# MLA latents and rope tables kept in DRAM between the two head-half passes of a hybrid decoder layer

**Trace summary.** How to read it: one execution, slowest core, us unless ns; L and a number is a source line. 1 busy time by engine, 2 the same in 40 slices (tenths; PEclk the granted TensorE clock), 3 DMA queues, 4 the chain that set the end, 5 groups by cost and what they waited for, 6 DMA issues and landing times.

```text
span 2981.3 us, 28342 instructions; the slowest of 8 cores (2959.0 to 2981.3 us)
## 1 busy us (share of the span) xinstructions
PE 1914.6 (64%) x7688; PEld 764.5 (26%) x7688; DVE 931.6 (31%) x1412; ACT 1164.3 (39%) x1866; POOL 448.6 (15%) x575
## 2 busy tenths in 40 slices
PE   1657777777425556566552555565675759797979
PEld 0223333333101212122220122221221214343434
DVE  0334444444513433433212333323324011111111
ACT  1336566667512426264451242342632712112120
POOL 2110101000031212112012121121110212111120
PEclk9667998989857778787875677787877959898989
DMA  5431311100240000000014202011010853101000
GB/s 103 146 127 43 112 44 57 57 1 1 49 36 28 15 29 15 29 15 1 1 44 42 42 22 78 22 43 50 22 42 15 113 129 69 50 15 43 22 36 29
DMA packets 74409, 136.54 MB, mean 46 GB/s; under 512 B 31472, under 2 KB 49136, under 8 KB 69648
## 3 DMA queue, kind: packets, MB, share of 16 engines
q1 hardware_dynamic: 24528, 106.39, 10.3%
q0 software_dynamic: 49728, 28.34, 7.7%
HBM read 128.71 MB, written 34.34 MB: 55 GB/s over the span
## 4 chain that ended last, share of the span: by engine, by line
PE 47%; ACT 15%; DMA 11%; issue 10%; DVE 10%; POOL 6%; ACTq 0%; SPq 0%; DVEq 0%; POOLq 0%
PE ps L431 11%; PE pp L431 8%; PE ps L1213 8%; PE ps L546 5%; PE pp L534 5%; ACT arena L602 5%; PE ps L565 3%; DMA arena<-w_in 3%; DMA arena<-w_uq 2%; POOL arena L1096 2%; PE ps L1117 2%; ACT arena L469 2%; DMA arena<-xo 2%; PE ps L724 1%; DVE arena L775 1%
## 5 line engine op out<-in xcount | busy, mean ns | idle before, releaser
L431 PE MATMUL ps<-arena 128*128 128x512 bf16 x1472 | 479.5, 471 | 308.7 <-POOL arena L1009 122.6
L602 ACT ACTIVATE arena<-pp 128x1024 bf16<-128x1024 f32 (+3 forms) x640 | 496.1, 818 | 131.8 <-PE pp L534 106.8
L534 PE MATMUL pp<-arena 128*128 128x512 bf16 (+1 forms) x1216 | 344.5, 365 | 150.5 <-ACT arena L602 149.2
L546 PE MATMUL ps<-arena 128*65 128x512 bf16 (+1 forms) x1216 | 338.4, 358 | 108.3 <-POOL arena L1096 40.9
L431 PEld LDWEIGHTS ps<-arena 128*128 128x128 bf16 x1472 | 160.3, 114 | 556.2 <-issue 473.4
L775 DVE TENSOR_TENSOR arena<-arena 128x512 bf16<-128x512 bf16 (+3 forms) x320 | 168.6, 542 | 224.5 <-ACT arena L602 223.5
L431 PE MATMUL pp<-arena 128*128 128x512 bf16 x1024 | 232.1, 391 | 6.2 <-DVE arena L403 6.2
L455 ACT ACTIVATE arena<-ps 128x512 bf16<-128x512 f32 (+1 forms) x144 | 85.2, 594 | 383.8 <-PE ps L431 382.7
L1213 PE MATMUL ps<-arena 128*128 128x512 bf16 x1024 | 226.6, 385 | 9.3 <-POOL arena L1205 6.2
L546 PEld LDWEIGHTS ps<-arena 128*65 128x65 bf16 x1216 | 122.1, 117 | 314.9 <-issue 269.8
L384 ACT ACTIVATE arena<-arena 128x1024 bf16<-128x1024 f32 x64 | 67.4, 1053 | 327.9 <-DMA arena<-h1s 250.5
(11 more groups left out here) (98 smaller groups left out, 1915.3 us busy)
## 6 DMA issues: line engine op xcount, KB each, us to landing
arena<-xnTs SPq DMA_DIRECT2D x24, 1024.0 KB, 5.0
arena<-xf SPq DMA_DIRECT2D x32, 512.0 KB, 5.1
arena<-xo SPq DMA_DIRECT2D x32, 512.0 KB, 4.3
arena<-w_ff POOLq DMA_DIRECT2D x16, 1024.0 KB, 36.2
xnTs<-arena SPq DMA_DIRECT2D x12, 1024.0 KB, 4.7
h1s<-arena SPq DMA_DIRECT2D x16, 512.0 KB, 2.9
arena<-h1s SPq DMA_DIRECT2D x16, 512.0 KB, 5.8
out<-arena SPq DMA_DIRECT2D x16, 512.0 KB, 2.8
```

What stands on the lines that cost most here:

```text
L431: R.mm([(lambda e, k=k: e.matmul(o, lhsT=W3[:, k, c0:c0 + ncol], rhs=xnT3[:, k, 0:n], start=(k == 0), stop=(k == nk - 1))) for k in range( ...
L534: R.mm([lambda e, o=o, kT=kT, q=q: e.matmul(o, lhsT=kT, rhs=q, start=True, stop=True)], reads=[KB, h["QB"]], writes=[SPB[pr]])
L546: R.mm([lambda e, oo=oo, v=v, pv=pv, k=k, nun=nun: e.matmul(oo, lhsT=v, rhs=pv, start=(k == 0), stop=(k == nun - 1))], reads=[VB, PBj], wr ...
L602: R.op("act", lambda e, src=src, pv3=pv3: e.activation(out=pv3, in_=src, func=AF.Exp, scale=scale), reads=[SPB[pr]], writes=[PBj])
```

**Starting point.**

| what | value |
|---|---|
| time, median of 3 runs | 2983.27 us (2982.41 to 2987.15) |
| the profiled execution's own time, and its span | 2982.84 us, 2981.3 us |
| PE busy / PE weight load | 64% / 26% of the span |
| DVE, ACT, POOL busy | 31%, 39%, 15% |
| PE busy, granted clock, 797 to 1546 us (first pass B) | 419.83 us, 0.74 |
| PE busy, granted clock, 1793 to 1985 us (in the second pass B) | 116.58 us, 0.79 |

**Reference program.**

```python
xn = rms_norm(x, norm_mix_g)
proj = einsum('bsd,de->bse', xn, w_in)
qa, ka, va, c_q, c_kv, k_rope = split(proj, cuts)      # c_q 768, c_kv 256, k_rope 32 columns
...                                                    # head group A: dilated attention
qb = einsum('bsr,re->bse', rms_norm(c_q, cq_norm_g), w_uq)      # 8 heads x 96
kv = einsum('bsr,re->bse', rms_norm(c_kv, ckv_norm_g), w_ukv)   # 8 heads x (64 + 64)
kb = concat([k_nope, k_rope broadcast to all heads])
qb, kb = rms_norm(qb, qnorm_b_g), rms_norm(kb, knorm_b_g)
# the 32 rope columns of qb and kb are rotated by the positions
out_b = causal_block_attention(qb, kb, vb)             # dense causal softmax
h = h + einsum('bse,ed->bsd', concat([out_a, out_b]), w_o)
h = h + square(relu(rms_norm(h) @ w_ff1)) @ w_ff2
```

**Change tried.** The first pass B now stores in DRAM what does not depend on the heads: for each key/value step the normalised latent (ckvs), the rotated, not yet scaled key (krgs) and the squares of the unrotated one (sqks); for each query step the two rope tables (trqs) and the normalised latent (cqs). The second pass loads these and no longer loads the columns of w_in, loads xnTs, prepares sine and cosine, or computes the latents, the tables and the shared key. All new transfers are issued by SyncE, into the same single buffers that the computation filled before.

```diff
--- before.py
+++ after.py
@@ -207,6 +207,11 @@
     h1s = nc.dram_tensor("h1s", [NOWN, D], F32, kind="Internal").ap()
     uscr = nc.dram_tensor("uscr", [8, 128, LU], BF16, kind="Internal").ap()
     xnTs = nc.dram_tensor("xnTs", [12, 128, 8 * 512], BF16, kind="Internal").ap()
+    cqs = nc.dram_tensor("cqs", [4, 128, 6 * 512], BF16, kind="Internal").ap()
+    ckvs = nc.dram_tensor("ckvs", [8, 128, 2 * 512], BF16, kind="Internal").ap()
+    krgs = nc.dram_tensor("krgs", [8, 64, 512], F32, kind="Internal").ap()
+    sqks = nc.dram_tensor("sqks", [8, 64, 512], BF16, kind="Internal").ap()
+    trqs = nc.dram_tensor("trqs", [4, 2, 48, 512], F32, kind="Internal").ap()
     dump_out = {}
 
     import contextlib
@@ -806,6 +811,11 @@
         H1S = [Buf(f"h1s{i}") for i in range(16)]
         PHC = {}
         W1B = [Buf(f"W1_{g}") for g in range(8)]
+        CQS = [Buf(f"cqs{i}") for i in range(4)]
+        CKVS = [Buf(f"ckvs{i}") for i in range(8)]
+        KRGS = [Buf(f"krgs{i}") for i in range(8)]
+        SQKS = [Buf(f"sqks{i}") for i in range(8)]
+        TRQS = [Buf(f"trqs{i}") for i in range(4)]
 
         def pass_B(hh):
             A.top = workB_base
@@ -870,12 +880,13 @@
             VBB = [Buf(f"Vb{k}") for k in range(32)]
             AB = AttnBufs()
 
-            for g in range(2):
-                R.dma("pool", Wc3[:, :, g * 512:(g + 1) * 512],
-                      w_in[:, 1536 + g * 512:1536 + (g + 1) * 512].rearrange("(k p) c -> p k c", p=128), writes=[WCB])
-            R.op("pool", lambda e: e.memset(Wc3[:, :, 1024:1152], 0.0), writes=[WCB])
-            R.dma("pool", Wc3[:, :, 1024:1040], w_in[:, 2560:2576].rearrange("(k p) c -> p k c", p=128), writes=[WCB])
-            R.dma("pool", Wc3[:, :, 1056:1072], w_in[:, 2576:2592].rearrange("(k p) c -> p k c", p=128), writes=[WCB])
+            if hh == 0:
+                for g in range(2):
+                    R.dma("pool", Wc3[:, :, g * 512:(g + 1) * 512],
+                          w_in[:, 1536 + g * 512:1536 + (g + 1) * 512].rearrange("(k p) c -> p k c", p=128), writes=[WCB])
+                R.op("pool", lambda e: e.memset(Wc3[:, :, 1024:1152], 0.0), writes=[WCB])
+                R.dma("pool", Wc3[:, :, 1024:1040], w_in[:, 2560:2576].rearrange("(k p) c -> p k c", p=128), writes=[WCB])
+                R.dma("pool", Wc3[:, :, 1056:1072], w_in[:, 2576:2592].rearrange("(k p) c -> p k c", p=128), writes=[WCB])
             skv = w_ukv[:, hh * 512:(hh + 1) * 512].rearrange("(k p) (h t d) -> p k h t d", p=128, t=2, d=64)
             Wuk4 = Wuk.rearrange("p (k h d) -> p k h d", k=2, h=4, d=128)
             Wuv4 = Wuv.rearrange("p (k h d) -> p k h d", k=2, h=4, d=64)
@@ -913,11 +924,12 @@
             tt_ = tmp_pool[0]
             pti = qg[:, 0:NBK].bitcast(I32)
             ptf = krg[:, 0:NBK]
-            R.dma("sp", pti, postm_d, writes=PREP)
-            R.op("dve", lambda e: e.tensor_copy(out=ptf, in_=pti), reads=PREP, writes=PREP)
-            R.op("dve", lambda e: e.tensor_tensor(out=r3(ang, 16), in0=ptf.unsqueeze(2).to_broadcast([128, NBK, 16]),
-                                                  in1=invf_row.unsqueeze(1).to_broadcast([128, NBK, 16]), op=ALU.mult),
-                 reads=PREP + [CONST], writes=PREP)
+            if hh == 0:
+                R.dma("sp", pti, postm_d, writes=PREP)
+                R.op("dve", lambda e: e.tensor_copy(out=ptf, in_=pti), reads=PREP, writes=PREP)
+                R.op("dve", lambda e: e.tensor_tensor(out=r3(ang, 16), in0=ptf.unsqueeze(2).to_broadcast([128, NBK, 16]),
+                                                      in1=invf_row.unsqueeze(1).to_broadcast([128, NBK, 16]), op=ALU.mult),
+                     reads=PREP + [CONST], writes=PREP)
 
             def reduce_and_sin(shift, dst):
                 W = PREP
@@ -943,8 +955,9 @@
                 R.op("dve", lambda e: e.tensor_scalar(out=rr, in0=rr, scalar1=-PI, scalar2=PI,
                                                       op0=ALU.max, op1=ALU.min), reads=W, writes=W)
                 R.op("act", lambda e: e.activation(out=dst, in_=rr, func=AF.Sin), reads=W, writes=[TM])
-            reduce_and_sin(0.0, sin_tm)
-            reduce_and_sin(PI / 2, cos_tm)
+            if hh == 0:
+                reduce_and_sin(0.0, sin_tm)
+                reduce_and_sin(PI / 2, cos_tm)
             sin3 = r3(sin_tm, 16)
             cos3 = r3(cos_tm, 16)
 
@@ -1012,29 +1025,41 @@
                         yield
 
             def s1_kv(c, xb):
-                R.dma("sp", xnT[xb], xnTs[c], reads=[XSD[c]], writes=[XNT[xb]])
+                if hh == 0:
+                    R.dma("sp", xnT[xb], xnTs[c], reads=[XSD[c]], writes=[XNT[xb]])
                 yield
 
             def s1_q(M, xb):
-                R.dma("sp", xnT[xb], xnTs[8 + M], reads=[XSD[8 + M]], writes=[XNT[xb]])
+                if hh == 0:
+                    R.dma("sp", xnT[xb], xnTs[8 + M], reads=[XSD[8 + M]], writes=[XNT[xb]])
                 yield
 
             def s2_kv(c, xb):
                 x3, XN = xnT3[xb], XNT[xb]
                 cols = slice(c * 512, (c + 1) * 512)
-                yield from c_norm(2, 768, G_CKV, ckv3, CKV, x3, XN)
-                yield from rope_tables(4 * c, 0)
-                bank = BP[0]
-                yield from proj_fm(bank, 0, 128, Wc3, 1024, 128, x3, 512, [WCB, XN])
-                for j in range(2):
-                    R.op("act", lambda e, j=j, bank=bank: e.activation(out=NB.sq[j][0:64, :], in_=ps[bank][0:64, :], func=AF.Square),
-                         reads=[PSB[bank]], writes=[NB.SQ[j]])
-                R.op("dve", lambda e, bank=bank: e.tensor_scalar(out=krg[0:64, :], in0=ps[bank][0:64, :],
-                                                               scalar1=gcols[0:64, G_KB:G_KB + 1], scalar2=None, op0=ALU.mult),
-                     reads=[PSB[bank], CONST], writes=[KRG])
-                yield
-                rope(krg, KRG, 0)
-                yield
+                if hh == 0:
+                    yield from c_norm(2, 768, G_CKV, ckv3, CKV, x3, XN)
+                    R.dma("sp", ckvs[c], ckv, reads=[CKV], writes=[CKVS[c]])
+                    yield from rope_tables(4 * c, 0)
+                    bank = BP[0]
+                    yield from proj_fm(bank, 0, 128, Wc3, 1024, 128, x3, 512, [WCB, XN])
+                    for j in range(2):
+                        R.op("act", lambda e, j=j, bank=bank: e.activation(out=NB.sq[j][0:64, :], in_=ps[bank][0:64, :], func=AF.Square),
+                             reads=[PSB[bank]], writes=[NB.SQ[j]])
+                    R.dma("sp", sqks[c], NB.sq[0][0:64, :], reads=[NB.SQ[0]], writes=[SQKS[c]])
+                    R.op("dve", lambda e, bank=bank: e.tensor_scalar(out=krg[0:64, :], in0=ps[bank][0:64, :],
+                                                                   scalar1=gcols[0:64, G_KB:G_KB + 1], scalar2=None, op0=ALU.mult),
+                         reads=[PSB[bank], CONST], writes=[KRG])
+                    yield
+                    rope(krg, KRG, 0)
+                    R.dma("sp", krgs[c], krg[0:64, :], reads=[KRG], writes=[KRGS[c]])
+                    yield
+                else:
+                    R.dma("sp", ckv, ckvs[c], reads=[CKVS[c]], writes=[CKV])
+                    R.dma("sp", krg[0:64, :], krgs[c], reads=[KRGS[c]], writes=[KRG])
+                    for j in range(2):
+                        R.dma("sp", NB.sq[j][0:64, :], sqks[c], reads=[SQKS[c]], writes=[NB.SQ[j]])
+                    yield
 
                 def final(hl, bank, rstd, RS):
                     R.op("dve", lambda e: e.scalar_tensor_tensor(
@@ -1061,8 +1086,17 @@
             def s2_q(M, xb):
                 x3, XN = xnT3[xb], XNT[xb]
                 qb = M % 2
-                yield from rope_tables(32 + 4 * M, 1)
-                yield from c_norm(6, 0, G_CQ, cq3, CQ, x3, XN)
+                if hh == 0:
+                    yield from rope_tables(32 + 4 * M, 1)
+                    R.dma("sp", trqs[M, 0], cosT[1][0:48, :], reads=[TRIG[1]], writes=[TRQS[M]])
+                    R.dma("sp", trqs[M, 1], sinT[1][0:48, :], reads=[TRIG[1]], writes=[TRQS[M]])
+                    yield from c_norm(6, 0, G_CQ, cq3, CQ, x3, XN)
+                    R.dma("sp", cqs[M], cq, reads=[CQ], writes=[CQS[M]])
+                else:
+                    R.dma("sp", cosT[1][0:48, :], trqs[M, 0], reads=[TRQS[M]], writes=[TRIG[1]])
+                    R.dma("sp", sinT[1][0:48, :], trqs[M, 1], reads=[TRQS[M]], writes=[TRIG[1]])
+                    R.dma("sp", cq, cqs[M], reads=[CQS[M]], writes=[CQ])
+                    yield
 
                 def final(hl, bank, rstd, RS):
                     R.op("act", lambda e: e.activation(out=qg, in_=ps[bank][:, :], func=AF.Copy,
```

**Effect.** Run time went down by 9.3%.

The changed kernel takes 2709.49 us against 2986.14 us before: 0.907 times as long (95% interval 0.905 to 0.909), 277 us less.

A forecast was written before the change was run, and what follows sets the result against it. The prediction took serial chains across engines, none full, to bound the second pass. 260 us removed, less 35 for loads and 20 for stores and sliding attention, gave 205 us net: 2778 us, range 2720 to 2845.

The forecast's parts named there:

- Step 1: Start of the second pass, GpSimd's queue: dropping the two large w_in loads takes out 23 us.
- Step 2: Second pass: removed chains of 29.1 us per query step, 117 us in all, and 15 us per key/value step, 120 us.
- Step 3: First pass's stores mostly drain behind work, third block's attention slides into the tail: 20 us lost for both.
- Step 4: Second pass: twelve loads at 2.9 us cost 35 us; query loads go early, key/value loads wait for their buffer.
- The rival to the forecast: Attention and projection set the second pass: 23 us saved, 36 first-pass stores cost 104 us: 3064 us; slower 0.03.

**Why the forecast had the direction and missed the size.**

**The main cause of the gain.** The second pass no longer recomputes what the first one had, and this work lay in serial chains on the path. The changed kernel took 0.907 of the time before, 277 us less. With the removed work gone, but the queued attention and output projection finished before each query step is begun, it took 2756 us, ratio 0.923: 228 us of the 277. The other 49 us come from the schedule: with shorter key/value steps, the attention and output projection of a block are still going when the next query step begins, and fill it. This is called the slide below.

**The step that failed.** The forecast took 225 us off, close to the 228, and then booked 20 us of loss for the first pass's stores and for attention sliding into the tail. The stores cost 1 us, and the slide was a gain of 49 us. That step makes 69 of the 72 us by which the gain was larger than forecast; the parts below follow the forecast's sum in order.

**Step 1, the weight loads: right.** The forecast took 23 us for the w_in loads at the front of the pass. With these loads alone put back the kernel took 2733 us, 24 us more (26 us in the one stretch that changed).

**Step 2, query and key/value steps: right in the sum, by luck, and not in the parts.** The forecast took 29.1 us for a query step and 15 us for a key/value step, less 2.9 us for the load of each: 105 us for four and 97 us for eight. With the queue finished before each query step, putting the key/value computation and the w_in loads back cost 104 to 106 us, so about 79 us for eight steps. That kernel took about 2860 us; the 124 us by which it was still below the 2984 us of the kernel before are what the query steps bring. So the forecast had 19 us too little for the query steps and 18 us too much for the key/value steps, and the two errors cancel: with the weights it had 225 us, and measured were 228.

A query step was worth more because the rows that the forecast read began at the first table copy and ended at the last latent scaling, and left the first and last waits of the chain out. The first query step of the second pass, which has nothing woven in in either kernel, shows the whole: from the last value copy ahead of it to the last head's queries it took 60.8 us before and 28.4 after (medians over the cores), 32 us less with its loads included. The two ends on VectorE's timeline of the slowest core, before (L1056, L1072) and after (L1081, L1106):

```profile
1691.92 0.43 DVE L1056 CAST arena<-ps 128x256 bf16<-128x256 f32 x1 [0.38 <-PE ps L1053]
...
1752.51 0.73 DVE L1072 TENSOR_TENSOR arena<-arena 128x512 bf16<-128x512 f32 x1
```

```profile
1651.74 0.43 DVE L1081 CAST arena<-ps 128x256 bf16<-128x256 f32 x1 [0.38 <-PE ps L1078]
...
1679.73 0.73 DVE L1106 TENSOR_TENSOR arena<-arena 128x512 bf16<-128x512 f32 x1
```

The key/value step was a guess of half of 31.4 us, the other half taken for attention and projection woven in. The chain alone, in the pass's second key/value step, where no attention is queued, shows how long it was: the timeline of VectorE of the kernel before, 1650 to 1700 us, from the last value copy of one step (L1056) to the scaling of the shared key in the next (L1032):

```profile
...
1657.80 0.43 DVE L1056 CAST arena<-ps 128x256 bf16<-128x256 f32 x1 [0.38 <-PE ps L1053]
1661.55 0.75 DVE L986 TENSOR_SCALAR arena<-ps,arena 128x512 bf16<-128x512 f32 x1 [3.33 <-ACT arena L984]
...
1675.56 0.74 DVE L1032 TENSOR_SCALAR arena<-ps,arena 64x512 f32<-64x512 f32 x1 [3.25 <-ACT arena L1030]
...
```

That is 18 us. Even here, with nothing woven in, the step fell by only 12 us, from 33.8 to 21.9 (medians over the cores): in the changed kernel its first matmuls wait for the load of the latent instead (6.67 us from 1629.09 us on, in the chain of waits of core 7). Over all eight steps it was 10 us each. Where much is woven in it was less: with the queue finished first, putting the key/value computation back lengthened the stretch to the third query step, two key/value steps, by 9 us. That fits the forecast's reason, that the chain had hidden attention and projection which then had to run elsewhere; how much each of the two makes was not measured apart.

**Step 3, what slides: wrong, and with the wrong sign.** The forecast booked attention sliding into the tail, together with the first pass's stores, as a loss of 20 us. The stores cost 1 us (the first pass went from 750 to 751 us), and the tail, from the last query step to phase C, grew by 6. But the slide as a whole was a gain. Before, a query step ran alone; busy time in the kernel before (window, length, then PE, PEld, DVE, ACT, POOL busy and counts, clock, DMA share, GB/s), core 7, the third query step of the second pass and, above it, the key/value steps ahead of it:

```profile
1920.00:2044.00 124.00, 80.50 (x296) 29.92 (x295) 36.71 (x56) 51.97 (x78) 25.62 (x42) 0.82 0.14 47
2044.00:2105.00 61.00, 33.55 (x107) 11.60 (x106) 26.98 (x40) 16.27 (x26) 3.47 (x3) 0.72 0.05 18
```

ScalarE was busy a quarter of that query step and GpSimd 3.47 us: room for woven work, and none was there. The reason is in the order in which the kernel records its work. A step is a generator that yields between its operations, and the queued work advances by one piece at each yield. A key/value step has 37 yields before and 21 after (by the code, waits for a shared PSUM bank aside); a query step has 52 and 21. The third of the four query blocks brings 48 groups of attention and 20 pieces of projection: this fits into the 74 yields of two key/value steps, and not into 42. So it ends before the query step in one kernel and inside it in the other; the first block, with 16 groups, ends before it in both. Finishing the queue before each query step takes just this away, and cost 0, 23 and 39 us in the stretches that end with the second, third and fourth query steps, with 7 us given back in the tail (medians over the cores; the slowest core lost 49 us). The kernel before, with its queue slowed to every second yield of the second pass and all recomputation kept, took 2944 us, ratio 0.986, 41 us less than at full pace: the key/value steps ahead of the last two query steps fell by 38 and 58 us, while these query steps grew by 22 and 14 and the tail by 20. Slowing the woven work down made the kernel faster.

TensorE's clock goes along with it. Where the queue was finished first, the third block's projection alone, 66 matmuls, had a granted clock of 0.61 over 46 us, so most of it at the lower of the two levels (1.2 GHz); the query step with the projection inside, 144 matmuls, had 0.85 over 56 us. That agrees with the Trainium skill, TensorE: Matmul & The Clock Gate, Part 1, which has the gate set by how busy the engine has been of late. How much of the 49 us the clock makes was not measured apart.

**Step 4, the loads: too small where they stood open.** The forecast let query loads go out during the step before, and charged 2.9 us for each step, 35 us in all. On the page of the changed kernel the loads of the latents landed after 3.3 us (key/value) and 4.4 us (query), in the median. In the changed kernel the loads of the second query step left SyncE's queue only behind the last residual store of the first block (1760.16 us), and the step's long run of matmuls started at 1768.62, 8 us later, after waiting for the latent. That step took 34.6 us where the first one took 28.4 (medians over the cores), and 28 us when the key/value computation was put back and the loads had more time, so about 6 us. The cost of all loads together was not measured apart.

**The rival to the forecast** was that attention and projection, not the removed chains, set the second pass, so that only the 23 us of weights are saved, while each store holds up its buffer: 3064 us. It is excluded by both of its halves: 228 us came off with the slide taken away, and the first pass grew by 1 us.

What stays open: the split of the 277 us depends on the order of taking apart, since the slide exists only once the key/value steps are short. Counted in place, in the changed kernel's own schedule and with the w_in loads on both sides, stored key/value latents are worth about 126 us (2859 us with them computed again, 2733 without), of which 79 are removed work and the rest the slide.

**What to carry to other kernels.**

Where background work advances at the yields of a foreground chain, count the yields whenever steps are shortened: they decide where the background work ends up, and this was worth 41 to 49 us here without a single instruction less. Work that slid from a step that already held some into one that stood idle was a gain here, not a displaced cost. And do not count a removed chain at its full length: 18 us of chain gave 12 where nothing was woven in, because a load took its place, and 10 on average.

**What the runs showed that was not expected.**

- Slowing the queued attention to half its pace made an unchanged computation 1.4% faster (ratio 0.986, 0.983 to 0.989).
- The first pass's 36 stores cost 1 us in all: 750 to 751 us, where 2.9 us for each would have been 104 us.
- In the changed kernel the time between query steps of the second pass hardly depends on the attention queued ahead of it: 114 to 121 us, with 16, 32 or 48 groups of attention queued.
